# SiLU from tanh with two products on VectorE, square roots by GpSimd's power, and a new place for slab requests

### What is the reference?

```python
def rms_norm(x, g):
    y = x * lax.rsqrt(jnp.mean(x * x, axis=-1, keepdims=True) + EPS)
    return y * g

def rglru_mixer(...):
    ...
    log_a = -LRU_C * r * softplus(-lru_lambda)
    a = jnp.exp(log_a)
    mult = jnp.sqrt(-jnp.expm1(2.0 * log_a))
    bx = mult * ig * xh
    ...                                  # h[t] = a[t] * h[t-1] + bx[t]

def reference(...):
    h = rms_norm(x, g_mix)
    ...                                  # S5 and RG-LRU branches, merge gates
    x = x + merged @ w_o
    h2 = rms_norm(x, g_ffn)
    x = x + (silu(h2 @ w_ffn_gate) * (h2 @ w_ffn_up)) @ w_ffn_down
    gate_p = sigmoid(rms_norm(x, g_ple_gate) @ w_ple_gate + b_ple_gate)
    e = rms_norm(p @ w_ple, g_ple)
    x = x + gate_p * e
    return rms_norm(x, g_final)
```

### What does the change do?

The SiLU of the FFN gate becomes a tanh on ScalarE and one product more on VectorE, (tanh(g/2) + 1) * g, with the factor 0.5 applied when the down product is added. Every square root, of norms and of RG-LRU tiles, leaves ScalarE: GpSimd makes them as a power with exponent -0.5 or 0.5, together with the scalar passes before them, and VectorE's reciprocals go. A slab that was asked for right behind the step that used its slot is asked for at the next dense step after it. Counts of semaphores change with these.

The order of the slab requests:

```diff
+    dense_steps = [n for n, (kind, _, _, _) in enumerate(steps) if kind in ("mg", "wo", "ffm", "dnm", "pg")]
     issue_at = {}
     for n in range(NSLOT, len(slabs)):
         end = slab_end[n - NSLOT]
-        issue_at.setdefault(dn_steps[end - 1] if isinstance(end, int) else step_of[end], []).append(n)
+        used = dn_steps[end - 1] if isinstance(end, int) else step_of[end]
+        issue_at.setdefault(next((k for k in dense_steps if k > used), used), []).append(n)
```

On GpSimd:

```diff
+            def rsqrt(out, total, summed, count, rooted, before):
+
+                e.wait_ge(summed, count)
+                e.tensor_scalar(out=out, in0=total, scalar1=1.0 / D, scalar2=EPS, op0=ALU.mult, op1=ALU.add).then_inc(rooted, 1)
+                e.wait_ge(rooted, 2 * before + 1)
+                e.tensor_tensor(out=out, in0=out, in1=nhalf_col, op=ALU.pow).then_inc(rooted, 1)
...
+                elif kind == "xs":
+                    n4 = 4 * b + i
+                    if n4 == 0:
+                        e.wait_ge(set_v, SET_V["init"])
+                    rsqrt(rcol[:, i:i + 1], stat[:, i:i + 1], xs_a, n4 + 1, xs_p, n4)
+                elif kind == "ns":
+                    q = 8 * b + 4 * i + j
+                    w = 4 + 4 * i + j
+                    rsqrt(rcol[:, w:w + 1], stat[:, w:w + 1], ns_a, q + 1, ns_p, q)
+                elif kind == "pe":
+                    k = 4 * b + i
+                    r = rcol[:, 12 + i:13 + i]
+                    rsqrt(r, r, pe_v, k + 1, pe_p, k)
+                elif kind == "pf":
+                    k = 4 * b + i
+                    rsqrt(rcol[:, 16 + i:17 + i], stat[:, 20 + i:21 + i], pf_a, k + 1, pf_p, k)
+                elif kind == "ld":
+                    m = 8 * b + i
+                    a2 = lru_buf(b, 3)
+                    e.wait_ge(lru_a, 2 * m + 2)
+                    e.tensor_scalar(out=a2, in0=a2, scalar1=1.0, scalar2=-1.0, op0=ALU.min, op1=ALU.mult).then_inc(root_p, 1)
+                    e.wait_ge(root_p, 3 * m + 1)
+                    e.tensor_scalar(out=a2, in0=a2, scalar1=1.0, scalar2=None, op0=ALU.add).then_inc(root_p, 1)
+                    e.wait_ge(root_p, 3 * m + 2)
+                    e.tensor_tensor(out=a2, in0=a2, in1=half_col.broadcast_to([128, TB]), op=ALU.pow).then_inc(root_p, 1)
```

On ScalarE:

```diff
                     e.activation(out=xn[i % 2], in_=xs, func=AF.Square, accum_out=stat[:, i:i + 1]).then_inc(xs_a, 1)
-                    e.wait_ge(xs_a, 2 * n + 1)
-                    e.activation(out=rcol[:, i:i + 1], in_=stat[:, i:i + 1], func=AF.Sqrt, bias=eps_col, scale=1.0 / D).then_inc(xs_a, 1)
...
-                elif kind == "ld":
-                    m = 8 * b + i
-                    e.wait_ge(lru_v, 5 * m + 2)
-                    e.activation(out=lru_buf(b, 3), in_=lru_buf(b, 3), func=AF.Sqrt, bias=one_col, scale=1.0).then_inc(lru_a, 1)
...
-                    evict(("fg", b, i), F(i % 4), bank_of(("fg", b, i)), AF.Silu)
+                    e.wait_ge(*fill_of(("fg", b, i)))
+                    e.activation(out=F(i % 4), in_=bank_of(("fg", b, i)), func=AF.Tanh, scale=0.5).then_inc(fth_a, 1)
```

On VectorE:

```diff
                     r = rcol[:, i:i + 1]
-                    e.wait_ge(xs_a, 2 * n + 2)
-                    e.reciprocal(out=r, in_=r).then_inc(xs_v, 1)
...
-                    e.wait_ge(xs_v, 2 * n + 1)
+                    e.wait_ge(xs_p, 2 * n + 2)
...
-                    e.wait_ge(lru_a, 3 * m + 2)
-                    e.tensor_scalar(out=a2, in0=a2, scalar1=1.0, scalar2=-1.0, op0=ALU.min, op1=ALU.mult).then_inc(lru_v, 1)
...
-                    e.wait_ge(lru_a, 3 * m + 3)
-                    e.wait_ge(lru_v, 5 * m + 2)
+                    e.wait_ge(root_p, 3 * m + 3)
+                    e.wait_ge(lru_v, 4 * m + 1)
                     e.tensor_tensor(out=ti, in0=ti, in1=a2, op=ALU.mult).then_inc(lru_v, 1)
...
                 elif kind == "ffe":
+                    e.wait_ge(fth_a, 22 * b + i + 1)
+                    e.scalar_tensor_tensor(out=F(i % 4), in0=F(i % 4), scalar=1.0, in1=bank_of(("fg", b, i)), op0=ALU.add, op1=ALU.mult).then_inc(drained[at[("fg", b, i)][0]], 1)
                     e.wait_ge(*drain_of(("fg", b, i)))
                     e.wait_ge(*fill_of(("fu", b, i)))
                     e.tensor_tensor(out=blk(hid, i), in0=F(i % 4), in1=bank_of(("fu", b, i)), op=ALU.mult).then_inc(drained[at[("fu", b, i)][0]], 1)
                 elif kind == "dne":
...
-                    e.tensor_tensor(out=t, in0=t, in1=bank_of(("dn", b, i, j)), op=ALU.add).then_inc(drained[at[("dn", b, i, j)][0]], 1)
+                    e.scalar_tensor_tensor(out=t, in0=bank_of(("dn", b, i, j)), scalar=0.5, in1=t, op0=ALU.mult, op1=ALU.add).then_inc(drained[at[("dn", b, i, j)][0]], 1)
```

More of the change, by code:

```diff
@@ L331, in build_nc @@
         rcol = sb("rcol", [128, 24], F32)
-        cst = sb("cst", [128, 2], F32)
+        cst = sb("cst", [128, 4], F32)
         ps = es.enter_context(nc.psum_tensor("ps", [128, 8, 512], F32))
@@ L356, in build_nc @@
         ns_v, ns_a, mrg_v = sem("ns_v"), sem("ns_a"), sem("mrg_v")
+        fth_a = sem("fth_a")
+        root_p, xs_p, ns_p, pe_p, pf_p = sem("root_p"), sem("xs_p"), sem("ns_p"), sem("pe_p"), sem("pf_p")
         pe_v, pe_a, px_v, pf_v, pf_a = sem("pe_v"), sem("pe_a"), sem("px_v"), sem("pf_v"), sem("pf_a")
@@ L361, in build_nc @@
         A4, U, A6 = w12[:, 0:2048], w12[:, 2048:4096], w12[:, 4096:6144]
-        eps_col, one_col = cst[:, 0:1], cst[:, 1:2]
+        one_col, half_col, nhalf_col = cst[:, 1:2], cst[:, 2:3], cst[:, 3:4]
         acc = lcx[:, 0:512]
@@ L377, in build_nc @@
         SET_A = 12
-        SET_V = {"init": 16, "lam": 18, "logm": 19, "theta": 24, "theta8": 29, "ang": 31, "angle": 35, "mag": 37, "cos": 40,
-                 "pow": 43, "cprime": 68, "E": 74}
+        SET_V = {"init": 17, "lam": 19, "logm": 20, "theta": 25, "theta8": 30, "ang": 32, "angle": 36, "mag": 38, "cos": 41,
+                 "pow": 44, "cprime": 68, "E": 74}
         SET_P = 16
@@ L457, in sp @@
                     if i >= 2:
-                        e.wait_ge(xs_v, 2 * (n - 1))
+                        e.wait_ge(xs_v, n - 1)
                     e.dma_start(out=stmp[:, (i % 2) * 1024:(i % 2 + 1) * 1024], in_=x_d[t0 + i * 128:t0 + (i + 1) * 128, :]).then_inc(dx[i % 2], 16)
@@ L488, in sp @@
                     if b + 1 < NB:
-                        e.wait_ge(xs_v, 8 * (b + 2))
+                        e.wait_ge(xs_v, 4 * (b + 2))
                         e.dma_start(out=gA[:], in_=gains_d[G_PLEG:G_PLEG + 1, :].broadcast_to([128, D])).then_inc(dgA, 16)
                 elif kind == "ffm" and i == 0:
-                    e.wait_ge(ns_v, 2 * (8 * b + 4))
+                    e.wait_ge(ns_v, 8 * b + 4)
                     e.dma_start(out=gB[:], in_=gains_d[G_PLE:G_PLE + 1, :].broadcast_to([128, D])).then_inc(dgB, 16)
                 elif kind == "pg" and i == 1 and b + 2 < NB:
-                    e.wait_ge(ns_v, 2 * (8 * b + 8))
+                    e.wait_ge(ns_v, 8 * b + 8)
                     e.dma_start(out=gA[:], in_=gains_d[G_MIX:G_MIX + 1, :].broadcast_to([128, D])).then_inc(dgA, 16)
                 elif kind == "pf":
-                    e.wait_ge(pf_v, 2 * (4 * b + i + 1))
+                    e.wait_ge(pf_v, 4 * b + i + 1)
                     e.dma_start(out=out_d[t0 + i * 128:t0 + (i + 1) * 128, :], in_=xr_tile(i)).then_inc(dout[i], 16)
@@ L570, in pool @@
                         e.wait_ge(*fill_of(("pb", b - 1, 7)))
-                    e.wait_ge(lru_v, 5 * m + 4)
+                    e.wait_ge(lru_v, 4 * m + 3)
                     e.tensor_copy(out=blk(A3, i), in_=lru_buf(b, 0)).then_inc(a3_p, 1)
@@ L618, in pe @@
                 elif kind == "xt":
-                    e.wait_ge(xs_v, 2 * (4 * b + i + 1))
+                    e.wait_ge(xs_v, 4 * b + i + 1)
                     turned(("xT", b, i), xn[i % 2])
@@ L710, in pe @@
                 elif kind == "nt":
-                    e.wait_ge(ns_v, 2 * (8 * b + 4 * i + j + 1))
+                    e.wait_ge(ns_v, 8 * b + 4 * i + j + 1)
                     turned(("nT", b, i, j), xnf[:, (j % 2) * D:(j % 2 + 1) * D])
@@ L794, in act @@
                         e.wait_ge(conv_v, 48 * b)
-                        e.wait_ge(lru_v, 40 * b)
+                        e.wait_ge(lru_v, 32 * b)
                     e.activation(out=xn[i % 2], in_=xs, func=AF.Square, accum_out=stat[:, i:i + 1]).then_inc(xs_a, 1)
-                    e.wait_ge(xs_a, 2 * n + 1)
-                    e.activation(out=rcol[:, i:i + 1], in_=stat[:, i:i + 1], func=AF.Sqrt, bias=eps_col, scale=1.0 / D).then_inc(xs_a, 1)
                 elif kind == "xt":
@@ L822, in act @@
                         e.wait_ge(a3_p, m)
-                        e.wait_ge(lru_v, 5 * m)
-                        e.wait_ge(lru_a, 3 * m)
+                        e.wait_ge(lru_v, 4 * m)
+                        e.wait_ge(lru_a, 2 * m)
                     evict(("r", b, i), tr, bank_of(("r", b, i)), AF.Tanh, bias=hc(C_BR + i), scale=0.5)
```

(48 more changed lines are left out.)

### What does the profiler show before the change?

One profiled execution on the slowest core, in us unless ns is written; L12 is line 12 of the kernel. 1 busy time (PEld: TensorE's weight loads), 2 busy tenths in 40 slices (PEclk: granted clock), 3 DMA queues, 4 the chain that ended last, 5 costly groups with the idle time before them and its releaser, 6 DMA issues.

```text
span 1655.2 us, 17647 instructions; the slowest of 8 cores (1607.6 to 1655.2 us)
## 1 busy us (share of the span) xinstructions
PE 1124.1 (68%) x5440; PEld 491.1 (30%) x5440; DVE 732.6 (44%) x1154; ACT 698.6 (42%) x949; POOL 226.0 (14%) x337
## 2 busy tenths in 40 slices
PE   0213335867876863868787865768786877979975
PEld 0002112333332321324333331324242332434431
DVE  4493573245644433334644534315644535331134
ACT  3424443525454253626545444624546426231126
POOL 1065010101121101101111101001111111101100
PEclk9656657989788877889879877779889878989987
DMA  9302104868445538688546546677736364999841
GB/s 179 74 13 43 28 7 98 132 145 153 77 82 100 93 60 170 121 185 132 94 72 102 93 83 136 137 167 125 126 64 116 62 105 84 203 163 153 141 69 51
DMA packets 87867, 175.45 MB, mean 106 GB/s; under 512 B 41120, under 2 KB 45280, under 8 KB 87776
## 3 DMA queue, kind: packets, MB, share of 16 engines
q0 software_dynamic: 38672, 132.24, 49.5%
q1 hardware_dynamic: 49104, 42.09, 8.9%
HBM read 293.93 MB, written 12.58 MB: 185 GB/s over the span
## 4 chain that ended last, share of the span: by engine, by line
PE 42%; DVE 14%; DMA 13%; ACT 12%; issue 12%; POOL 3%; SPq 3%; DVEq 1%; ACTq 0%; POOLq 0%
PE ps L605 22%; PE ps L728 9%; PE ps L708 3%; DMA stmp<-x 3%; DMA slot<-wall 3%; DMA w<-u_rows 2%; SPq L469 2%; DMA dtab<-s5d 2%; DVE lcx L1077 2%; ACT L759 2%; ACT xnf L866 1%; PE ps L679 1%; PE ps L750 1%; DMA z_rows<-w 1%; DVE hm L1094 1%
## 5 line engine op out<-in xcount | busy, mean ns | idle before, releaser
L605 PE MATMUL ps<-h,slot 128*128 128x512 bf16 x1408 | 336.5, 399 | 32.2 <-ACT ftmp L759 26.6
L518 POOL DMA_DIRECT2D slot<-wall x260 | 138.5, 536 | 1172.9 <-PE ps L605 823.2
L605 PE MATMUL ps<-hm,slot 128*128 128x512 bf16 x896 | 245.2, 426 | 76.3 <-ACT hm L759 61.7
L605 PEld LDWEIGHTS ps<-h,slot 128*128 128x128 bf16 x1408 | 142.4, 102 | 222.2 <-issue 78.0
L728 PE MATMUL ps<-slot,hid 128*128 128x512 bf16 x704 | 163.6, 395 | 17.4 <-ACT ftmp L759 11.9
L1199 DVE TENSOR_TENSOR hid<-ftmp,ps 128x512 bf16<-128x512 f32 x88 | 61.0, 693 | 240.7 <-ACT ftmp L759 182.8
L605 PEld LDWEIGHTS ps<-hm,slot 128*128 128x128 bf16 x896 | 91.9, 106 | 211.1 <-issue 134.6
L759 ACT ACT_TABLE_LOAD x73 | 93.7, 1283 | 76.1 <-POOL A L572 43.3
L1174 DVE SCALAR_TENSOR_TENSOR ftmp<-ftmp,ps 128x512 f32<-128x512 f32 x64 | 43.5, 687 | 171.0 <-PE ps L605 125.7
L759 ACT ACTIVATE hm<-ps,hcol 128x512 f32<-128x512 f32 x64 | 40.6, 686 | 165.7 <-PE ps L632 165.7
L866 ACT ACTIVATE xnf<-x_res 128x1024 bf16<-128x1024 f32 x32 | 33.8, 1056 | 171.6 <-PE ps L728 111.2
(11 more groups left out here) (168 smaller groups left out, 1459.8 us busy)
## 6 DMA issues: line engine op xcount, KB each, us to landing
slot<-wall POOLq DMA_DIRECT2D x220, 512.0 KB, 7.1
slot<-wall POOLq DMA_DIRECT2D x32, 384.0 KB, 6.8
stmp<-x SPq DMA_DIRECT2D x16, 512.0 KB, 8.1
x_res<-x SPq DMA_DIRECT2D x16, 512.0 KB, 12.1
out<-x_res SPq DMA_DIRECT2D x16, 512.0 KB, 9.8
gB<-gains SPq DMA_DIRECT2D x8, 512.0 KB, 14.7
gA<-gains SPq DMA_DIRECT2D x6, 512.0 KB, 7.6
u_rows<-w SPq DMA_DIRECT2D x8, 256.0 KB, 5.2
```

Of the source, the lines that this page charges most:

```text
L518: e.dma_start(out=slots[n % NSLOT][:, 0:size], in_=src[:, 0:size]).then_inc(dslab[n % NSLOT], 16)
L605: mm = e.matmul(bank, lhsT=w[:, c0 + k * step:c0 + k * step + 128], rhs=rhs(k), start=(k == 0), stop=(k == kt - 1))
```

### What were the times without the change?

| | before |
|---|---|
| time, median of 3 runs | 1662.8 us |
| profiled execution: its own time, span of its slowest core | 1656.82 us, 1655.2 us |
| busy: TensorE matmul, VectorE, ScalarE, GpSimd | 1124.1, 732.6, 698.6, 226.0 us |
| granted TensorE clock, mean of the two dies | 0.830 and 0.834 of full speed |
| ACT_TABLE_LOAD on ScalarE, all lines | 168 of 1283 ns, 215.7 us |
| square roots of RG-LRU tiles on ScalarE (L835) | 32, mean 723 ns |
| square roots of 128x1 columns on ScalarE (L798, L868, L889, L907) | 80, mean 297 ns |
| VectorE's product for the FFN (L1199) | 88, mean 693 ns |
| one chunk of the last block's FFN, 352 matmuls in 77.96 us on the chain | 3.5 us |

### What was expected?

TensorE was taken as bound, in three blocks, by waits on a serial chain through VectorE, ScalarE and GpSimd. Tiles' 95 us and norms' 40 us gave 1663 - 135, about 1528 us; predicted 1530 us, range 1455 to 1690.

### What happened to the run time?

Change in run time: +148.3%.

| | before | after |
|---|---|---|
| time, median of 4 executions | 1662.6 us | 4117.9 us |
| span of the slowest core in the profiled execution | 1655.2 us | 4108.0 us |
| TensorE matmul busy | 1124.1 us | 1140.2 us |
| VectorE busy | 732.6 us | 788.9 us |
| ScalarE busy | 698.6 us | 440.9 us |

The ratio of after to before is 2.483, with a 95% interval of 2.4626 to 2.5033. In some executions the cores of one die show a lower granted clock and take some per cent longer; ratios and their intervals leave those executions out, so they can differ a little from the quotient of two medians.

What follows compares the result with a forecast made beforehand.

Steps and rivals of the forecast that it cites:

- I take 3 us for the power.: Each recurrence tile's root on GpSimd: the power assumed to take 3 us, the nearest row being a product of 1124 ns.
- its rival: Recurrence tiles: a 13 us power makes VectorE wait in each of 32, about 1848 us; slower by over 2% had 0.21.
- a tile saves about 4 us: 24 tiles give 95 us.: Recurrence tiles in the three blocks whose FFN carries recurrences: shed table loads, less the power, save about 95 us.
- fits its idle time: FFN on VectorE: the added product, about 0.69 us per chunk, was said to fit VectorE's idle time.
- the norms' small roots, 40 us: Norms: 80 small roots shed about 50 more table loads, 64 us, of which 40 us counted as on the path.
- the place of the slab requests is worth nothing: Weight slabs: later requests are worth nothing by themselves, with nine slabs in the ring.
- Break-even of the power "near 7 us": Recurrence tiles: a GpSimd power of near 7 us would cancel the change's expected gain.

### Why was the prediction wrong?

The forecast was 1530 us, and faster with a chance of 0.70; the kernel took 4117.9 us.

**The main cause is the duration of one operation: GpSimd's power over a 128x512 tile takes 82.1 us, and 32 of them hold up the rest one after the other (32 x 82.1 = 2629 us, against a loss of 4117.9 - 1662.6 = 2455).** For 28 of them VectorE waits directly, and these make 56% of the chain that ends last; for the other four it waits for a product of GpSimd's that stands behind the power in GpSimd's order, 84 us each. With that one operation exchanged for a product in the same place, the kernel took 1607.1 us; with the tile's root alone moved to GpSimd in the kernel before, 4233.2 us. No other part of the change makes the kernel slower than it was.

- **The step that failed: "I take 3 us for the power."** No row had a power; the nearest was a product of 1124 ns over the same columns, and the power took 73 times as long. The forecast was 1663 us less a gain of 135, 95 of it from the recurrence tiles and 40 from the norms; its rival asked what a power of 13 us would do, and came to 1848 us. That rival was right as a mechanism: each tile waits for the root in VectorE's order, and the time grows by 32 x what the power takes beyond the assumption. With 82.1 us in place of 13, its sum gives 1663 - 135 + 32 x 79.1 = 4059 us, 59 below the measurement. That it comes so near is partly luck: the gain in it is about 80 us too large, and about 80 us of slack are left out, and the two cancel. The range, 1455 to 1690 us, held neither 4118 nor the rival's 1848: I had put the far end of the unknown at 13 us, and the whole chance of 0.21 for "slower by over 2%", which begins at 1696 us, lay outside it.

- The Trainium skill, GPSIMD Engine Reference, section 3.1 (Elementwise — side-by-side cycle accounting), gives about 2.6 cycles an element for a two-input `tensor_tensor`, and measures it for an add. At the 1.2 GHz with which that section reckons for GpSimd, 512 columns would be 1.1 us, an estimate. The product's 1162 ns agree with it; the power's 82.1 us do not, and that section does not speak of a power.

- **Wrong: "a tile saves about 4 us: 24 tiles give 95 us."** I read one recurrence tile of 20.3 us with four table loads in it (5.1 us), and multiplied by the 24 tiles beside an FFN. The 4 us do not even come out of the figures beside them: 5.1 of loads and 0.7 of the Sqrt, less 3 for the power, are 2.8, and the two passes on GpSimd, which measured 2.0 and 1.6 us, had no term. And 95 us are 32 in each of the three stretches of FFN and recurrences, while in the one read TensorE waited for ScalarE only 20.1 us of 169 in all, and was busy with matmuls 131.5. With a product in the power's place these waits fell to 5.4 us, but waits for VectorE rose from 15.7 to 22.6 and for the S5 branch's rows, which a DMA brings, from 2.9 to 5.1: net 5.6 us a stretch. The loads do stand on the chain that ended last in that tile; when they go, another wait ends last. With a power as cheap as a product the gain would have been 53 us in all (1660.5 to 1607.1).

- **Wrong in part: VectorE's added product for the FFN "fits its idle time".** By its busy share it does (49% with a product in the power's place). But it stands between the tanh and the release of the bank, and takes its turn in VectorE's order. With the tile's root back on ScalarE TensorE waited 14.5 us a stretch for this product, against 12.7 us before for the SiLU with its loads. SiLU by tanh gave nothing: 1638.3 us with it, 1640.3 us without it, in kernels with the norms' roots on GpSimd and the tile's on ScalarE, although 45 table loads (58 us of ScalarE's time) went with it. What it gives where the tile's root is cheap too was not measured alone.

- **Right in kind, half in size: the norms' small roots, 40 us.** The forecast counted 40 us for table loads that the 80 roots of 128x1 shed. With them alone moved to GpSimd, the kernel took 1640.3 us, 1.1% (0.7 to 1.5%) below the kernel before, or 12 to 24 us. A power of one column takes 558 ns, so the same operation that ruins the tile is cheap here.

- **Right: the place of the slab requests is worth nothing**: 1639.2 us with the new place and 1638.3 with the old, in kernels with the tile's root on ScalarE. Even behind powers of 82 us TensorE waited for slabs of weights only 16.8 us in the whole of the changed kernel.

- **Break-even of the power "near 7 us": it is about 5.5.** With the power over 32 columns alone, 5.65 us each, the kernel took 1664.0 us, 1.0038 times before (1.0006 to 1.007). Counted from a product of 1.2 us in its place, the first 2.5 to 2.7 us a tile are slack, and each us beyond counts 32 times; this fits both widths of the power (5.65 and 82.1 us).

- The Trainium skill, ScalarE: Activation LUTs, section "What ACT_TABLE_LOAD costs", gives 1283 ns for a load and about 1380 ns of drain beside it. The load agrees (1283 ns in every group). The drain is not seen in this trace: in the kernel before, a Sqrt ended at 878.06 us, the next load began at 878.08 and the tanh behind it at 879.37.

A fall of TensorE's clock is not a cause. The mean granted clock went from 0.83 to 0.63 while TensorE's busy share went from 68% to 28%: in a stretch of 80 us with two matmuls (260 to 340 us) it was 0.50, the lower of its two levels (1.2 and 2.4 GHz). The matmuls' busy time is 1140.2 us against 1124.1, 16 us more.

### What carries over to other kernels?

Before moving a function to another engine, get the duration of that very operation at that very width from a row; a cheap operation of the same shape bounds nothing, and with no row the range has to hold an order of magnitude or two. Count what a loop can gain by the waits of the bound engine over the whole stretch, not by the loads in one tile. In this kernel GpSimd's power pays for single columns (558 ns), not for tiles (160 ns for each column of 128 rows).

### What was not expected of the hardware?

- GpSimd's power costs about 160 ns a column: 558 ns for 128x1, 5646 ns for 128x32, 82146 ns for 128x512. Over a tile it varied little (81.9 to 82.7 us in 32).
- The pass with a minimum and a product (128x512, f32) takes 2028 ns on GpSimd, and 474 ns on VectorE in the kernel before (means of 32); the pass on GpSimd with a single sum takes 1561 ns.
- GpSimd's pass over one column takes 292 ns in 64 cases and 999 ns in the 16 of the embedding's norm, which read and write the same column behind a VectorE sum. What makes the difference was not tested.
